# A routed expert stage in twelve blocks of 128 slots in place of thirteen

## The edit

Group 0 now has three blocks as the other groups have: expert 0 takes 96 slots of block 0, expert 1 takes the last 32 of block 0 and the first 64 of block 1, the less loaded of experts 2 and 3 the last 64 of block 1, and the more loaded of them all of block 2. Groups 1 to 3 follow in blocks 3 to 11. Only experts 0 and 1 have fixed turns; `load_tie` and two more instructions on VectorE put them in the middle ranks. The weights of turn 2 are asked for as soon as the order of turns is written, before the token table is stored, and the remaining loads are issued in another order.

```diff
--- before.py
+++ after.py
@@ -38,15 +38,14 @@
 
 
 
-    blocks = [[(0, 0, 4)]]
-    for single, a in ((1, 2), (6, 7), (11, 12)):
-        blocks += [[(single, 0, 4)],
-                   [(a, 0, 4)], [(a + 1, 0, 3), (a + 2, 3, 4)], [(a + 2, 0, 2), (a + 3, 2, 4)]]
+    blocks = [[(0, 0, 3), (1, 3, 4)], [(1, 0, 2), (2, 2, 4)], [(3, 0, 4)]]
+    for a in (4, 8, 12):
+        blocks += [[(a, 0, 4)], [(a + 1, 0, 3), (a + 2, 3, 4)], [(a + 2, 0, 2), (a + 3, 2, 4)]]
     return blocks
 
 
-SINGLE = {0: 0, 1: 1, 6: 2, 11: 3}
-RANKED = {a + r: 4 * g + r for g, a in ((1, 2), (2, 7), (3, 12)) for r in range(4)}
+SINGLE = {0: 0, 1: 1}
+RANKED = {2: 3, 3: 0, **{x: x for x in range(4, 16)}}
 LANES = block_lanes()
 NBLK = len(LANES)
 LAST = {x: b for b, lanes in enumerate(LANES) for x, _, _ in lanes}
@@ -124,13 +123,11 @@
     t_["tok_low"] = np.tile(np.where(tok < NT, tok % 32, 0).astype(float), (1, 2))
     t_["iota4"] = np.tile(np.arange(4.0), (P, 1))
     x = np.arange(E)
-    single = np.array([FIRST[t] for t in sorted(SINGLE)])
-    ranked = np.array([0] + [FIRST[t] for t in sorted(RANKED) if RANKED[t] % 4 == 0])
-    base = np.where(x < 4, CAP * single[x % 4] - 96 * x, CAP * ranked[x // 4])
-    t_["slot0"] = np.tile(base.astype(float), (P, 1))
-    t_["lane_step"] = np.tile(np.where(x < 4, 0.0, float(LANE)), (P, 1))
-    t_["load_scale"] = np.tile(np.where(x < 4, 0.0, 4.0), (P, 1))
-    t_["load_tie"] = np.tile(3.0 - x % 4, (P, 1))
+    ranked = np.array([FIRST[t] for t in (3, 4, 8, 12)])
+    t_["slot0"] = np.tile(CAP * ranked[x // 4].astype(float), (P, 1))
+    t_["lane_step"] = np.tile(np.where(x < 4, float(LANE - 3 * CAP), float(LANE)), (P, 1))
+    t_["load_scale"] = np.tile(np.where(x < 2, 0.0, 4.0), (P, 1))
+    t_["load_tie"] = np.tile(np.where(x < 2, 0.5 - x, 3.0 - x % 4), (P, 1))
     t_["expert"] = np.tile(x.astype(float), (P, 1))
     t_["block0"] = np.tile(np.arange(NBLK + 1) * float(CAP), (P, 1))
     t_["item"] = np.tile(np.arange(float(OVER)), (P, 1))
@@ -260,8 +257,8 @@
         sg = v3(u, 2, FF); u += 2 * FF
         hh = v3(u, 2, FF); u += 2 * FF
         XB.append(v2(u, D)); u += D
-        YA.append(xg[:, 1, :])
-        YB.append(xgT[1].rearrange("p k c -> p (k c)"))
+        YA.append(xg[:, NBLK % 2, :])
+        YB.append(xgT[NBLK % 2].rearrange("p k c -> p (k c)"))
         hT = [v3(u + n * FF, FT, P) for n in range(2)]; u += 2 * FF
         yst = v3(u, 2, D); u += 2 * D
         yab = v4(o_rwkv + 4 * 4096, 5, 2, D)
@@ -535,18 +532,31 @@
                             sp.dma_start(xres[par_rows(h), 0, c], src[:, c]).then_inc(sem("ld_rows0"), 16)
             sp.wait_ge(sem("logit_ps"), 5)
             sp.wait_ge(sem("x1_st"), 80)
+            sp.wait_ge(sem("slots"), 1)
+            ids = {}
+
+            def load_mix(x):
+                ids[x] = sp.value_load(turn_i[0:1, RANKED[x]:RANKED[x] + 1], min_val=0, max_val=E - 1)
+                load_turn("gate", x, ids[x])
+                load_turn("up", x, ids[x])
+
+            def load_down(x):
+                load_turn("down", x, ids[x])
+
+            load_mix(2)
             sp.wait_ge(sem("slots"), 2)
             sp.dma_start(infod[0:NP_, :].rearrange("(i p) c -> p i c", p=P), info_i[:, 0:4, :]).then_inc(sem("x1_st"), 16)
             sp.dma_start(infod[NP_:NT, :], info_i[0:NS, 4, :]).then_inc(sem("x1_st"), 16)
-            ids = {}
-            for x in range(2, E):
-                ids[x] = SINGLE[x] if x in SINGLE else \
-                    sp.value_load(turn_i[0:1, RANKED[x]:RANKED[x] + 1], min_val=0, max_val=E - 1)
-                if x < E - 1:
-                    load_turn("gate", x, ids[x])
-                    load_turn("up", x, ids[x])
-                    if x >= 4:
-                        load_turn("down", x - 2, ids[x - 2])
+            sp.wait_ge(sem("chosen"), 3)
+            load_down(2)
+            for x in range(3, 6):
+                load_mix(x)
+            load_down(3)
+            for x, downs in ((6, (4, 5)), (7, (6, )), (8, (7, )), (9, ()), (10, (8, )), (11, (9, 10)), (12, (11, )),
+                             (13, ()), (14, (12, ))):
+                load_mix(x)
+                for d in downs:
+                    load_down(d)
 
             def store_rows(i):
                 r = trows(i)
@@ -554,16 +564,15 @@
                 sp.dma_start(o_["y_rows"][i * P:i * P + r, :], XB[i % 3][0:r]) \
                   .then_inc(sem(f"ld_rows{i}" if i < 2 else "out"), 16)
 
-            load_turn("down", 13, ids[13])
             sp.wait_ge(sem("gate_ps"), LAST[12] + 1)
             sp.wait_ge(sem("up_ps"), LAST[12] + 1)
             for r_ in range(2):
                 sp.dma_start(ln2[:, r_, :], i_[("ln2_g", "ln2_b")[r_]][0:1, :].to_broadcast([P, D])) \
                   .then_inc(sem("ld_norm"), 16)
-            load_turn("down", 14, ids[14])
-            load_turn("gate", 15, ids[15])
-            load_turn("up", 15, ids[15])
-            load_turn("down", 15, ids[15])
+            load_down(13)
+            load_down(14)
+            load_mix(15)
+            load_down(15)
             for i in range(5):
                 store_rows(i)
             more = sp.value_load(flag_i[0:1, :], min_val=0, max_val=OVER)
@@ -663,7 +672,7 @@
                                         in_offset=bass.IndirectOffsetOnAxis(ap=list_i[:, t:t + 1], axis=0)) \
                     .then_inc(sem("late_in"), 16)
             pool.wait_ge(sem("up_ps"), LAST[12] + 1)
-            pool.wait_ge(sem("y_st0"), 16 * (LATE // 2))
+            pool.wait_ge(sem("y_st0"), 16 * ((LATE + 1) // 2))
             pool.wait_ge(sem("y_st1"), 16 * (LATE // 2))
             gather_early(0)
             gather_early(1)
@@ -2096,13 +2105,16 @@
             dve.tensor_copy(CN, before_)
             dve.tensor_copy(CT, ps[:, RANKB, 5 * E:6 * E])
             L(TT(KEY, KEY, C("load_tie"), ALU.add))
+            L(TT(KEY[:, 2:3], KEY[:, 2:3], KEY[:, 3:4], ALU.subtract))
+            L(TSc(KEY[:, 3:4], KEY[:, 2:3], -1.0, None, ALU.mult))
             L(TT(T64, by_group(KEY).unsqueeze(2).to_broadcast([P, 4, 4, 4]),
                  by_group(KEY).unsqueeze(3).to_broadcast([P, 4, 4, 4]), ALU.is_gt))
             L(dve.tensor_reduce(RNK, T64.rearrange("p g e f -> p (g e) f"), AX, ALU.add))
             STT(SL, RNK, 96.0, C("slot0"), ALU.mult, ALU.add)
             STT(GA, RNK, 0.5, C("lane_step"), ALU.is_gt, ALU.mult)
-            L(STT(GC, RNK, 2.5, C("lane_step"), ALU.is_gt, ALU.mult))
-            TT(GC, GC, GA, ALU.add)
+            TSc(ST, RNK, 0.5, float(LANE), ALU.is_gt, ALU.mult)
+            L(TSc(GC, RNK, 2.5, float(LANE), ALU.is_gt, ALU.mult))
+            TT(GC, GC, ST, ALU.add)
             L(TT(SL, SL, GA, ALU.add))
             TT(PO, CN, bi(SL), ALU.add)
             L(TT(W5, CN, bi(GC), ALU.add))
```

## What the kernel has to compute

```python
def routed_moe(x, w_router, router_bias, w_gate, w_up, w_down):
    probs = jax.nn.softmax(x @ w_router, -1)
    sel = (probs + router_bias).reshape(..., N_EXPERT_GROUPS, EXPERTS_PER_GROUP)
    best = jnp.argmax(lax.top_k(sel, TOP_K)[0].sum(-1), -1)     # one group per token
    _, local = lax.top_k(in_group, TOP_K)                       # two experts in it
    ...
    h = jax.nn.silu(einsum("btd,edf->btef", x, w_gate)) * einsum("btd,edf->btef", x, w_up)
    h = h * gates[..., None]
    return einsum("btef,efd->btd", h, w_down)
```

## The kernel as it stood

| | before |
|---|---|
| median of 3 runs | 878.27 us (875.3 to 880.53) |
| the profiled execution | 877.14 us, span 875.3 us |
| granted TensorE clock, mean of the span | 0.947 |
| TensorE matmul (PE) busy | 776.1 us, 89% |
| VectorE (DVE), ScalarE (ACT), GpSimd (POOL) busy | 42%, 21%, 8% |
| share of the chain that ended last: gate and up matmuls, L1292 | 18% |
| the same: down matmuls, L1315 | 9% |
| q1, the queue of the weight loads | 130.33 MB, 38.8% of 16 engines' span |
| whole span, memory read and written | 143.65 MB and 21.87 MB, 189 GB/s |

### Profiler output for the unedited kernel

One profiled execution on the slowest core, in us unless ns is written; L12 is line 12 of the kernel. 1 busy time (PEld: TensorE's weight loads), 2 busy tenths in 40 slices (PEclk: granted clock), 3 DMA queues, 4 the chain that ended last, 5 costly groups with the idle time before them and its releaser, 6 DMA issues.

```text
span 875.3 us, 15637 instructions
## 1 busy us (share of the span) xinstructions
PE 776.1 (89%) x6843; PEld 477.1 (55%) x6843; DVE 364.1 (42%) x684; ACT 181.4 (21%) x396; POOL 70.2 (8%) x84
## 2 busy tenths in 40 slices
PE   6999999999998799987999953999999999999830
PEld 5777776666688789975644541444334433443210
DVE  1000377877555755536655557200000000000976
ACT  2321234435133222240300010011111111111200
POOL 0030000000000000004240001000000000103230
PEclk9999999999979999998999965999999999999975
DMA  5892111000070000000069512799889998999862
GB/s 196 281 382 75 58 49 49 24 1 1 23 209 3 3 16 4 4 3 1 17 200 420 222 37 72 301 425 352 332 342 428 428 403 346 426 404 398 327 240 106
DMA packets 36314, 166.52 MB, mean 190 GB/s; under 512 B 13572, under 2 KB 16132, under 8 KB 29844
## 3 DMA queue, kind: packets, MB, share of 16 engines
q1 hardware_dynamic: 26432, 130.33, 38.8%
q0 software_dynamic: 7280, 25.96, 8.1%
q10 hardware_dynamic: 2532, 9.21, 2.7%
HBM read 143.65 MB, written 21.87 MB: 189 GB/s over the span
## 4 chain that ended last, share of the span: by engine, by line
PE 76%; DVE 11%; DMA 6%; issue 3%; ACT 3%; POOL 1%; ACTq 0%; POOLq 0%; DVEq 0%
PE ps L1292 18%; PE ps L762 16%; PE ps L1315 9%; PE ps L1172 7%; PE ps L970 2%; PE ps L954 2%; DMA arena<-expert_rows,smalli 2%; PE ps L988 2%; PE ps L942 1%; PE ps L1278 1%; PE ps L809 1%; DVE arena L1801 1%; PE ps L917 1%; PE ps L781 1%; DMA expert_rows<-arena 1%
## 5 line engine op out<-in xcount | busy, mean ns | idle before, releaser
L1292 PE MATMUL ps<-arena 128*32 128x512 f32 (+2 forms) x800 | 183.3, 595 | 1.9 <-issue 1.0
L762 PE MATMUL ps<-arena 128*128 128x256 f32 (+1 forms) x640 | 164.2, 414 | 1.6 <-DVE arena L1701 1.6
L762 PEld LDWEIGHTS ps<-arena 128*128 128x128 f32 x640 | 121.0, 192 | 36.8 <-issue 1.9
L1292 PEld LDWEIGHTS ps<-arena 128*32 128x32 f32 (+2 forms) x800 | 68.0, 139 | 108.2 <-issue 106.9
L1315 PE MATMUL ps<-arena 128*32 128x512 f32 (+2 forms) x400 | 93.2, 601 | 6.6 <-ACT arena L1631 6.6
L2192 DVE TENSOR_TENSOR arena<-arena,ps 128x512 f32<-128x512 f32 x13 | 8.9, 688 | 159.7 <-PE ps L1292 159.7
L1315 PEld LDWEIGHTS ps<-arena 128*32 128x32 f32 (+2 forms) x400 | 33.5, 140 | 57.7 <-issue 50.8
L1172 PE MATMUL ps<-arena 128*128 128x512 f32 (+1 forms) x160 | 62.9, 594 | 0.0
L1172 PEld LDWEIGHTS ps<-arena 128*128 128x128 f32 (+1 forms) x160 | 26.0, 178 | 33.0 <-issue 32.4
L2198 DVE COPY arena<-ps 128x512 f32<-128x512 f32 x13 | 9.0, 691 | 65.3 <-PE ps L1315 65.3
L635 POOL DMA_INDIRECT arena<-x_rows,smalli x13 | 12.3, 947 | 290.0 <-PE ps L1278 206.9
(11 more groups left out here) (350 smaller groups left out, 1034.2 us busy)
## 6 DMA issues: line engine op xcount, KB each, us to landing
arena<-in_w_gate SPq DMA_DIRECT2D x16, 2048.0 KB, 10.2
arena<-in_w_up SPq DMA_DIRECT2D x16, 2048.0 KB, 13.4
arena<-in_w_down SPq DMA_DIRECT2D x16, 2048.0 KB, 17.1
arena<-in_win SPq DMA_DIRECT2D x20, 512.0 KB, 3.7
expert_rows<-arena POOLq DMA_DIRECT2D x15, 512.0 KB, 11.9
expert_rows<-arena ACTq DMA_DIRECT2D x10, 512.0 KB, 9.8
arena<-in_wo SPq DMA_DIRECT2D x1, 4096.0 KB
arena<-in_x_prompt ACTq DMA_DIRECT2D x4, 512.0 KB, 6.6
```

The costliest lines, as they stand in the source:

```text
L762: ins = mm(ps[:, bank_of[part, ct], 0:n], ring[:, ct % RING, k, :], xT[:, k, lo:lo + n], start=k == 0, stop=k == KT - 1)
L1292: ins = mm(ps[lo:hi, bank, :], xgT[b % 2][:, k, lo:hi], W[place(nm, x)][:, k, :], start=k == 0, stop=k == KT - 1)
```

## Timing with the edit

New time over old: 0.9851, so faster.

The changed kernel took 864.32 us (864.04 to 864.66, 4 runs) against 876.95 us before, median of 4 runs (a fourth run, of 875.63 us, has moved it from the 878.27 us of three); the ratio is estimated at 0.9851, with a 95% interval from 0.9817 to 0.9885. The kernel is faster by 12.6 us by these medians (13.1 us by the spans of the two profiled executions, 875.3 and 862.2 us). The loop for overflowing pairs did not run: the chain of the profile after ends with the late rows, as before.

What follows compares the result with a forecast made beforehand. The prediction took TensorE to set the time in the expert stage: 878.3 us, less 22.2 for the removed block, plus 0.5 for VectorE and 2 for waiting on weights, gives 858.6 us, range 851 to 868 us.

Steps and rivals of the forecast that it cites:

- 22.2 us for the block: Expert stage, TensorE: the change removes one whole block from the path, 22.2 us less (one block costs 22.24 us).
- 0.5 us for new work on VectorE: Ahead of the first gather: three short added operations on VectorE, under 1 us, 0.5 us in the sum.
- 2 us for waits for weights: Near the end, gate weights of turn 15 behind down loads of turns 13 and 14: 0 to 5 us waiting, likeliest 2.
- A split block costs what a whole one does: Expert stage, TensorE: parts of a block split into lanes run side by side, so the new shapes change nothing.
- All weights in time: Expert stage loads: some 98 MB take some 228 us and fit between about 536 and 784 us; single deadlines in question.
- in the expert stage TensorE sets the time: From 543.57 us to the last down product, ending at 842.96 us, TensorE has only one long wait, 6.62 us.
- The tail behind the last down product: After the last block: the remaining 32 us stay as they were.
- The risk of overflow: Smaller rooms for experts: one pair left over runs 12 more blocks, 430 us more, about 1290 us; slower kernel 0.07.

## Afterwards

### Why the prediction was right, and which term was off

**The main cause.** One block of 128 slots less takes 19.9 us off TensorE's path up to the last early block (one whose rows are gathered and combined while the last three blocks run), and 6.7 us of that are lost again behind it: one more load of 2.1 MB, the down weights of turn 13 (the expert that begins the last block but one), now shares the DMA engines with that block's store and with the gathers that follow. The forecast was 858.6 us, in a range of 851 to 868; measured were 864.32 us. It was summed from 878.3 us, less 22.2 us for the block, with 0.5 us for new work on VectorE and 2 us for waits for weights. Measured were 876.95 us to start from, 19.9 us for the block and the new work together, and 6.7 us of contention in place of the waits. The block was forecast rightly; that the time fell into the range with another loss than the one that was asked about is owed to the width of the range, and 1.3 us of the start to chance.

Five kernels show the loss from both sides, by the time from the copy of the last early block's down product to the start of the second combine on VectorE:

| kernel | down weights of turn 13 start | store | copy to second combine | time |
|---|---|---|---|---|
| thirteen blocks | a block earlier | 9.10 us | 34.5 us | 876.95 us, 878.16 us in the second session |
| thirteen blocks, that load held back | with those of turn 14, beside the store | 10.98 us | 41.5 us | 885.08 us |
| twelve blocks (the change) | with those of turn 14, beside the store | 10.82 us | 41.2 us | 864.32 us |
| twelve blocks, old order of loads | with those of turn 14, beside the store | 10.97 us | 42.8 us | 864.83 us |
| twelve blocks, that load left out | not at all | 8.63 us | 34.2 us | 857.95 us |

**What a block is worth: right, a little too high.** The forecast took 22.2 us for it. The path up to the last early block became 19.9 us shorter. Of the difference, 1.5 us arise in front: block 1 starts at 563.53 us and not at 562.00 us. Some 0.5 us of them are the start of block 0 (544.03 against 543.57 us), which the forecast had as its term for VectorE, and 1.1 us lie in block 0, where the granted clock of TensorE was 0.50 still from 546 to 549 us, against 0.78 before (0.50 is 1.2 GHz, 1.00 is 2.4 GHz). It is no property of the lanes, since the twelve blocks with the old order of loads ran the same block 0 in 15.82 us, like the 15.85 us before, and not in 16.77 us; what holds the clock back is not settled. The remaining 0.8 us fit the forms of the blocks, though no run tests it: two whole blocks are 584.02 - 562.00 = 22.0 us apart, while one split in halves took 650.72 - 628.28 = 22.4 us to the next, and behind block 0 the change took two whole ones away and put in one that is split in halves.

**A split block costs what a whole one does: right to 0.4 us.** The gate and up products took 13.97 us in four lanes, 13.98 us in halves and 13.92 us whole. The Trainium skill says the same of packed products, in "TensorE: Matmul & The Clock Gate", section "Part 3: Packing small matmuls — row/col tiling": tiles at different positions of the array run at the same time, so that their span is close to that of one product. This trace agrees, with 128 instructions in 13.97 us where 32 took 13.92 us.

**All weights in time: right, and the reason of the loss was still missed.** No product waited for weights. The forecast saw that the down loads of turns 13 and 14 would start together close to the early gathers, some 10 to 11 MB in one stretch, and asked what this does to the gate weights of turn 15, with 0 to 5 us of waiting. Those came in time. Those that came late were the gathers: their first combine started 33.7 us after the copy (797.42 - 763.75), where it had been 25.8 us (809.37 - 783.61).

**The step that failed** is "in the expert stage TensorE sets the time" up to its last down product. It was read from TensorE's waits, which showed only one of 6.62 us. But the chain that ended last leaves TensorE three down products ahead of its last one, and goes over a store, a gather and a row of combines on VectorE; TensorE's last down product is placed by a copy between those combines. So weights were waited for by 0 us and not 2, and a term that the sum did not have, store and gathers, measured 6.7 us. The tail behind the last down product did stay, as the forecast said: 32.3 us before, 31.4 us after. Leaving the load out gave 6.4 us back (857.95 against 864.32 us), and holding it back by a block in the old kernel cost 6.9 us (885.08 against 878.16 us), although nothing waits for it there. Without the load the twelve blocks were 20.2 us faster than the kernel before of the same session (878.16 us): the worth of the block, whole.

**The visible wait was not the loss.** TensorE's new wait of 4.75 us ahead of a down product looks like the missing time. With the copy that it waits for put ahead of the first combine, the wait was gone and the time was 865.54 us, no better than 864.32 us.

**The order of the loads gave nothing.** With the twelve blocks and the old order of loads the kernel took 864.83 us. Places coming free, and not the queue, set when the last loads start.

**The risk of overflow did not come true.** The forecast gave 7% to a slower kernel; the loads of these inputs fit the smaller rooms. Other inputs were not tried.

**Why one load costs more than its bytes.** At the 430 GB/s that the memory reaches in this stage, 2.1 MB take 4.9 us, and 6.4 to 7 us were measured. The load slows two steps that follow each other: the store of 512 KB by 1.7 us (9.10 to 10.82 us), and then the gathers of the first tile, from 12.4 us to 18.5 us between the issue of the last of them and their combine. Beside weight loads GpSimd's queue, which carries the gathers, moved 0.22 MB in 2 us; where the weight queue had run empty it moved 0.75 MB in 2 us. In the kernel before, such a pause fell just behind the first gathers; the load fills it, and in their first 8 us the gathers' queue moved 0.45 MB where it had moved 1.45 MB. Thirteen blocks with the load held back showed 0.45 MB too, and twelve blocks without it 1.46 MB. The first combine so starts 7.9 us later, and 1.2 us of that are made good, since before the second combine had waited for its own gathers. A store of 512 KB at the quiet end of the same execution took 2.61 us. The Trainium skill states, in "DMA: Bandwidth & Descriptors", section "Issuing engines are not separate DMA queues", that transfers started by ScalarE, SyncE and GpSimd run on the same 16 DMA engines and interleave. These traces agree: the store is issued by ScalarE, the gathers by GpSimd and the load by SyncE, and in 2 us of the changed kernel (781.38 to 783.38 us) the queue of the gathers and that of the weights moved 0.22 and 0.67 MB side by side. Why the engines share their time among the queues in these parts was not tested.

### What to carry to other kernels

When a stage is shortened on its busiest engine, look at where the chain that ended last leaves that engine; from there on, the store, the gather and the combine behind it set the end, and a wait that then shows on the busy engine may be an echo of them. Removing a block can also pull a load of a later block into the stretch of such steps, as it did here: ask which small transfer on the path will now run beside a large one that is wanted only later. The clean test takes one such load out of the stretch in one kernel and puts it into the stretch in the other.

### What the hardware showed that was not expected

- A load of 2.1 MB that nothing waited for made the kernel 6.4 to 6.9 us slower through transfers of 512 KB that ran beside it, more than its own 4.9 us at 430 GB/s.
- The queue with the gathers moved 0.75 MB in 2 us while the weight queue was empty, and 0.22 MB in 2 us beside weight loads. The time went with the loss of a pause in the weight queue, and not with the bytes alone: the weight queue moved only 1.0 MB more in the 34 us behind the copy (9.47 against 10.49 MB).
- A store of 512 KB took 2.61 us on quiet DMA engines and 8.6 to 11.0 us beside weight loads of 2.1 MB.
- Block 0 took 15.8 us or 16.8 us with the same amount of products, by how long the granted clock stayed at 0.50: 16.77, 16.85 and 16.91 us in the three twelve-block kernels that ask for the weights of turn 2 early, 15.82 us in the one that does not, and 15.85 and 16.07 us in the thirteen-block kernels. Whether the early load is the cause was not tested, and each of these times is that of one execution.
